# A two-layer MLP at the end of a long kernel: second layer as seven block products for eight (Strassen), and the two layers interleaved in quarters

## The edit

The first layer keeps its products, in four quarters of eight units. After each quarter comes the part of the second layer that uses its eight hidden blocks. There, two weight units (two output blocks) and two token halves form a 2 x 2 block product, which before were eight products of 128 x 128 weights and 256 tokens for each pair of hidden blocks; now they are seven, of sums and differences. GpSimd makes the four sums of weights (`add_weights`), VectorE the four sums of hidden blocks (`sum_m`); sums are rounded and rested like the weights, in "pieces" of which five have room (before: two units). Seven products go to four PSUM banks of 256 columns; ScalarE copies two partial results out of PSUM (`keep`), and VectorE combines and adds all of them into `x` (`post_...`), in 16 steps "down", four after each quarter. All second-layer matmuls have 256 columns. The normalisation of the first token half no longer runs between matmuls. The tiles for the hidden blocks hold seven 256-token tiles for each of four pairs, and other tiles moved to make room.

```diff
+def tail_steps():
+
+    for q in range(TAIL_QUARTERS):
+        for i in range(DB):
+            yield "up", q, i
+        for p in range(DB // 2):
+            yield "down", q, p
...
+        a_bank, b_bank, c_bank, d_bank = (k.ps[:, b, 0:2 * P] for b in (4, 5, 6, 7))
...
+        def produced(n):
+
+            if n < 0:
+                return DB + 2
+            kind = TAIL_STEPS[n][0]
+            return min(TAIL_PIECE[TAIL_STEPS[n]] + (2 if kind == "up" else 6), N_PIECES - 1)
+
+        def new_pieces(n):
+            return list(range(produced(n - 1) + 1, produced(n) + 1))
...
+                def down(q, p):
+                    n, base = downs["down", q, p], TAIL_PIECE["down", q, p]
+
+                    def multiply(out, piece, half, idx, start, rs=range(4)):
+                        for r in rs:
+                            if p == 0:
+                                pe.wait_ge(m_rested.sem, m_rested.at(3 * (4 * q + r) + (1 if idx == B11 else 2 if idx in (B21, B22) else 3)))
+                            at = half * HALF + r * P
+                            mm = product(pe, out, w.parts(base + piece, at, at + P), (m_hi[:, r, idx, :], m_lo[:, r, idx, :]),
+                                         start and r == 0, r == 3, skip_group_check=True)
+                        return mm
+
+                    parts = ((range(3),), (range(3, 4),)) if p == 0 else ((range(4),),)
+                    for first, (rs,) in enumerate(parts):
+                        ends = rs.stop == 4
+                        if not first:
+                            w.ready(pe, base)
+                            if n:
+                                pe.wait_ge(posted.sem, posted.at(8 * n - 6))
+                        mm = multiply(a_bank, 0, 0, B11, True, rs)
+                        if ends:
+                            mm.then_inc(made.sem, made.up())
+                        if not first:
+                            w.ready(pe, base + 1)
...
+                        if n and not first:
+                            pe.wait_ge(posted.sem, posted.at(8 * n - 1))
+                        mm = multiply(c_bank, 1, 1, T1, True, rs)
+                        if ends:
+                            mm.then_inc(w.freed.sem, w.freed.up())
+                    pe.wait_ge(copied.sem, copied.at(2 * n + 1))
+                    multiply(a_bank, 0, 1, B21, False).then_inc(w.freed.sem, w.freed.up())
+                    w.ready(pe, base + 2)
+                    pe.wait_ge(posted.sem, posted.at(8 * n + 1))
+                    multiply(b_bank, 2, 0, T3, False).then_inc(made.sem, made.up())
+
+                    def fourth():
+                        w.ready(pe, base + 3)
+                        if n:
+                            pe.wait_ge(posted.sem, posted.at(8 * n))
+                        else:
+                            pe.wait_ge(m_added.sem, m_added.at(1))
+                        multiply(d_bank, 3, 0, T4, True).then_inc(w.freed.sem, w.freed.up())
+
+                    if n + 1 == len(downs):
+                        fourth()
+                    pe.wait_ge(copied.sem, copied.at(2 * n + 2))
+                    multiply(c_bank, 2, 1, B22, False).then_inc(w.freed.sem, w.freed.up())
+                    if n + 1 < len(downs):
+                        fourth()
 
...
+                def cast_m(pair, c):
+                    q, r = divmod(pair, 4)
...
+                    if c == 0:
+                        act.wait_ge(h_done.sem, h_done.at(2 * pair + 1))
+                        act.copy(m_hi[:, r, B11, :], quads[:, pair % 2, 0, :]).then_inc(m_cast.sem, m_cast.up())
+                    elif c == 1:
+                        act.wait_ge(h_done.sem, h_done.at(2 * pair + 2))
+                        act.copy(m_hi[:, r, B21:B22 + 1, :], quads[:, pair % 2, 2:4, :]).then_inc(m_cast.sem, m_cast.up())
+                    else:
+                        act.wait_ge(m_summed.sem, m_summed.at(3 * pair + 3))
+                        act.copy(m_hi[:, r, T1:, :], tsum[:, :, :]).then_inc(m_cast.sem, m_cast.up())
+
+                def keep(to, bank, n, last_read):
+                    if n:
+                        act.wait_ge(posted.sem, posted.at(8 * (n - 1) + last_read))
+                    act.copy(to, bank).then_inc(copied.sem, copied.up())
+
...
+                for n, step in enumerate(TAIL_STEPS):
+                    kind, q, i = step
+                    pieces = new_pieces(n)
+                    if kind == "up":
+                        nth = DB * q + i
+                        for x in pieces:
+                            w.round(act, x, sums, summed)
+                        w.wait(act, TAIL_PIECE[step])
+                        if nth >= 4:
+                            act.wait_ge(m_rested.sem, m_rested.at(3 * (nth // 2 - 1)))
+                        act.activation(hid[:, nth // 2 % 2, nth % 2, :], k.ps[:, nth % 4, :], ACT.Relu).then_inc(relu_done.sem, relu_done.up())
+                        if i % 2 == 0:
...
+                        act.wait_ge(made.sem, made.at(3 * d + 1))
+                        keep(E1, a_bank, d, 4)
+                        for x in pieces[:1]:
+                            w.round(act, x, sums, summed)
+                        w.wait(act, base + 1)
+                        keep(E5, c_bank, d, 6)
+                        for x in pieces[1:]:
+                            w.round(act, x, sums, summed)
+                        if q + 1 == TAIL_QUARTERS and i:
...
+                def add_weights(step):
+                    d, u = downs[step], TAIL_UNIT[step]
...
+                    pool.tensor_tensor(S1, b[:, 0:HALF], b[:, HALF:], ALU.add).then_inc(summed.sem, summed.up())
+                    pool.wait_ge(a_in, a_full)
+                    pool.wait_ge(summed.sem, summed.at(4 * d + 1))
+                    pool.tensor_tensor(S2, S1, a[:, 0:HALF], ALU.subtract).then_inc(summed.sem, summed.up())
+                    pool.tensor_tensor(S3, a[:, 0:HALF], b[:, 0:HALF], ALU.subtract).then_inc(summed.sem, summed.up())
+                    pool.wait_ge(summed.sem, summed.at(4 * d + 2))
+                    pool.tensor_tensor(S4, a[:, HALF:], S2, ALU.subtract).then_inc(summed.sem, summed.up())
+
+                for n, (kind, q, i) in enumerate(TAIL_STEPS):
+                    if n + 1 < len(TAIL_STEPS) and TAIL_STEPS[n + 1][0] == "down":
+                        add_weights(TAIL_STEPS[n + 1])
+                    if kind == "up":
+                        nth = DB * q + i
+                        x = hid[:, nth // 2 % 2, nth % 2, :]
+                        pool.wait_ge(relu_done.sem, relu_done.at(nth + 1))
+                        pool.tensor_tensor(x, x, x, ALU.mult).then_inc(h_done.sem, h_done.up())
...
+                def rest_m(pair, c):
...
+                    dve.wait_ge(m_cast.sem, m_cast.at(3 * pair + c + 1))
+                    dve.tensor_tensor(m_lo[:, r, x, :], whole, m_hi[:, r, x, :], ALU.subtract).then_inc(m_rested.sem, m_rested.up())
+
+                def sum_m(pair):
+                    x = quads[:, pair % 2, :, :]
+                    dve.wait_ge(h_done.sem, h_done.at(2 * pair + 2))
...
+                    dve.tensor_tensor(tsum[:, 0:2, :], x[:, 1:4:2, :], x[:, 0:2, :], ALU.subtract).then_inc(m_summed.sem, m_summed.up())
+                    dve.wait_ge(m_summed.sem, m_summed.at(3 * pair + 1))
+                    dve.tensor_tensor(tsum[:, 2, :], x[:, 3, :], tsum[:, 0, :], ALU.subtract).then_inc(m_summed.sem, m_summed.up())
+                    dve.wait_ge(m_summed.sem, m_summed.at(3 * pair + 2))
+                    dve.tensor_tensor(tsum[:, 3, :], x[:, 2, :], tsum[:, 2, :], ALU.subtract).then_inc(m_summed.sem, m_summed.up())
...
+                def post_second(d, p):
+                    dve.wait_ge(made.sem, made.at(3 * d + 2))
...
+                    post(dve.tensor_tensor(U2, E1, b_bank, ALU.add))
+
+                def post_first(d, p):
+                    w.wait(dve, TAIL_PIECE["down", d // 4, p])
+                    add_x(2 * p, 0, a_bank, mlp_factor(2 * p))
...
+                    add_x(2 * p, 1, U2, mlp_factor(2 * p))
+
+                def post_third(d, p):
+                    dve.wait_ge(made.sem, made.at(3 * d + 3))
+                    post(dve.tensor_tensor(U3, E1, b_bank, ALU.add))
+
+                def post_both(d, p):
+                    dve.wait_ge(posted.sem, posted.at(8 * d + 4))
+                    b = 2 * p + 1
+                    at = k.xT[:, b, :].rearrange("p (e t) -> p e t", e=2)
+                    post(dve.scalar_tensor_tensor(at, U3.unsqueeze(1).broadcast_to([P, 2, 2 * P]), mlp_factor(b), at, ALU.mult, ALU.add))
+                    dve.wait_ge(copied.sem, copied.at(2 * d + 2))
...
+                    add_x(b, 1, E5, mlp_factor(b))
+
+                def post_fifth(d, p):
+                    w.wait(dve, TAIL_PIECE["down", d // 4, p] + (2 if d + 1 < len(downs) else 3))
+                    dve.wait_ge(posted.sem, posted.at(8 * d + 3))
```

(182 more changed lines are left out.)

193 lines of the change are left out of this document (104 added, 89 removed).

## The program it belongs to

```python
def sq_relu_mlp(h, w1, w2):
    return jnp.square(jax.nn.relu(h @ w1)) @ w2
...
        x = x + g1 * y
        x = x + g2 * sq_relu_mlp(modulate(x, norm2_g[l], sh2, sc2), w_mlp1[l], w_mlp2[l])
...
    return rmsnorm_2(x, final_norm_g)
```

## The kernel as it stood

| what | us |
|---|---|
| median of three runs (lowest, highest) | 1907.15 (1905.52, 1910.77) |
| span of the profiled execution | 1907.8 |
| TensorE matmuls busy | 1794.9 (94%) |
| VectorE busy | 996.6 (52%) |
| ScalarE busy | 652.1 (34%) |
| GpSimd busy | 350.4 (18%) |

### Profiler output for the unedited kernel

The page is one execution under the profiler, slowest core; times in us unless marked ns, Lnnn a source line. Parts: engine busy times, 40 slices in busy tenths (PEclk is TensorE's granted clock), DMA queues, the critical chain, the costliest instruction groups (busy, mean ns, idle before and its releaser), DMA issues. The chain is left out here.

```text
span 1907.8 us, 44979 instructions
## 1 busy us (share of the span) xinstructions
PE 1794.9 (94%) x19187; PEld 1327.8 (70%) x19187; DVE 996.6 (52%) x1844; ACT 652.1 (34%) x1233; POOL 350.4 (18%) x508
## 2 busy tenths in 40 slices
PE   6999989999989979999989999989998999999998
PEld 5777667777766763343357776767777787888887
DVE  7666445555467641121177865756667674323334
ACT  5455443534323222221145632021212343213421
POOL 1000054524344421101000000013222011001100
PEclk9999999999999979989999999999998999999999
DMA  6222111101149579999971213510001423332331
GB/s 228 81 92 75 58 62 42 37 31 42 53 133 366 189 290 380 409 408 407 409 267 56 67 34 126 182 56 15 25 11 62 166 90 121 99 99 89 99 99 45
DMA packets 76430, 267.18 MB, mean 140 GB/s; under 512 B 11408, under 2 KB 13840, under 8 KB 74832
## 3 DMA queue, kind: packets, MB, share of 16 engines
q1 hardware_dynamic: 65040, 236.02, 34.2%
q10 hardware_dynamic: 5616, 15.99, 2.4%
q0 software_dynamic: 5584, 12.40, 1.8%
HBM read 250.27 MB, written 21.50 MB: 142 GB/s over the span
## 5 line engine op out<-in xcount | busy, mean ns | idle before, releaser
L218 DVE TENSOR_TENSOR weights_lo<-ring,weights_hi 128x1024 fp32r<-128x1024 f32 (+1 forms) x134 | 165.7, 1239 | 146.5 <-ACT weights_hi L214 146.5
L214 ACT CAST weights_hi<-ring 128x1024 fp32r<-128x1024 f32 (+1 forms) x134 | 137.0, 1025 | 240.3 <-PE ps L244 228.4
L243 PE MATMUL ps<-wide_b_round,weights_hi 128*128 128x512 f32 (+1 forms) x368 | 135.4, 368 | 0.0
L242 PE MATMUL ps<-mlp_hi,weights_hi 128*128 128x512 f32 (+1 forms) x327 | 121.3, 371 | 1.2 <-DVE weights_lo L218 1.1
L244 PE MATMUL ps<-mlp_hi,weights_lo 128*128 128x512 f32 (+1 forms) x327 | 120.5, 368 | 0.0
L243 PE MATMUL ps<-mlp_lo,weights_hi 128*128 128x512 f32 (+1 forms) x327 | 120.4, 368 | 0.0
L242 PE MATMUL ps<-wide_a_round,weights_hi 128*128 128x512 f32 x216 | 91.7, 424 | 0.6 <-DVE wide_b_round L735 0.6
L242 PE MATMUL ps<-h_tail,weights_hi 128*128 128x512 f32 x232 | 91.4, 394 | 0.7 <-DVE weights_lo L218 0.6
L244 PE MATMUL ps<-h_tail,weights_lo 128*128 128x512 f32 x232 | 91.1, 393 | 0.0
L243 PE MATMUL ps<-h_tail_rest_round,weights_hi 128*128 128x512 f32 x232 | 90.4, 390 | 0.0
L4589 POOL TENSOR_TENSOR h_scaled<-h_scaled 128x512 f32<-128x512 f32 x32 | 33.8, 1056 | 297.9 <-ACT h_scaled L4563 297.9
(11 more groups left out here) (694 smaller groups left out, 4195.1 us busy)
## 6 DMA issues: line engine op xcount, KB each, us to landing
ring<-stream_in SPq DMA_DIRECT2D x207, 512.0 KB, 3.4
moe_ring<-stream_in SPq DMA_DIRECT2D x112, 512.0 KB
wide_b<-stream_in SPq DMA_DIRECT2D x32, 512.0 KB
w_mod<-w_mod_in ACTq DMA_DIRECT2D x24, 512.0 KB, 6.6
xT<-w_mod_in SPq DMA_DIRECT2D x16, 512.0 KB, 4.3
gates_parked<-gates_late SPq DMA_DIRECT2D x14, 256.0 KB, 2.6
na_rel<-rel_in POOLq DMA_DIRECT2D x4, 640.0 KB, 4.2
xT<-xT_in SPq DMA_DIRECT2D x4, 512.0 KB, 5.8
```

The source lines that it names most:

```text
L214: act.copy(self.hi[:, i % self.n, at:], w[:, at:]).then_inc(self.cast.sem, self.cast.up())
L218: ins = eng.tensor_tensor(self.lo[:, i % self.n, at:], self.unit(i)[0][:, at:], self.hi[:, i % self.n, at:], ALU.subtract)
L242: pe.matmul(out, left[0], right[0], start=start, stop=False, **kw)
L243: pe.matmul(out, left[0], right[1], start=False, stop=False, **kw)
```

## On the chip

The kernel now needs 1.8% more time.

The median of four runs after the change was 1941.33 us (1938.39 to 1944.87), against 1906.34 us (1903.41 to 1910.77) before: a ratio of 1.0183, 95% interval 1.0159 to 1.0207. The kernel is about 35 us slower.

A forecast was written before the change was run, and what follows sets the result against it. The prediction took TensorE to bound the MLP (busy 85.00 of 85.00 us in a stretch). Its terms, -13 products, +13 switches, +6 steps, +2 end, -1 weight buffers, sum to +7 us: 1914 us, range 1898 to 1925.

The forecast's parts named there:

- The products' gain: Second layer: 768 matmuls of 512 columns (174 us) become 1344 of 256 columns at 0.120 us (161 us), giving 13 us.
- The switch from the first layer to the second: End of each quarter: last hidden block's dependent chain, about 6 us, against 3.5 us of independent matmuls; 2.5 us lost each.
- The first quarter: First switch between the layers: 3 us more lost, where the weight sums wait for VectorE's modulation sums.
- The steps of the second layer: "Down" steps: 0.5 us lost on twelve, 1.4 on three of the last quarter; 10 us at most, 6 counted.
- the forecast's chain: Within a "down" step: third product's copy, rounding, three rests, five additions until its bank is free, about 10.5 us round.
- The end: After the last product: the first half's normalisation no longer runs between products, costing 2 us.
- The gain ahead of the MLP: Before the MLP: more weight buffers give 1 us back.
- The forecast's way to a faster time: Last block's chain better hidden, VectorE keeps up with the steps: most of the 13 us stays, 1898 us; faster given 0.27.

## Looking back

### Why the prediction was wrong

Forecast were 1914 us (1898 to 1925), 7 us more than before: 13 gained by fewer products, 13 lost where the first layer gives way to the second, 6 in the steps of the second layer, 2 at the end, 1 regained ahead of the MLP. 1941.3 us were measured. The direction (slower, given 0.48) was right, the size wrong by 27 us.

**The main cause.** GpSimd's four weight sums in each of the 16 steps slow VectorE, which is what TensorE waits for in the second layer, and make its own square of the last hidden block late. The forecast had no term for them. With the sums made in the first step only, the kernel took 1921.5 us instead of 1941.3; with GpSimd doing additions of the same size that nobody used, 1941.1. So some 20 of the 35 us are GpSimd's work as such. No run separated VectorE's delay from the late square; by TensorE's waits, those for hidden blocks fell from 11.5 to 8.0 us without the sums, those for rests of weights (what rounding leaves of them) and for additions that free a PSUM bank from 13.0 to 2.9. The rest of the loss in the profiles is 6.6 us at the end, 5.7 in the first layer and 2.4 in the second, less 1.7 ahead of the MLP.

The trace shows VectorE's delay: an addition of 128 x 256 with both tensors in SBUF took 701 ns on average, 480 with the sums left out, while the same addition with one tensor in PSUM took 476 and 477; a rest of 128 x 1024 weights 1.45 and 1.22 us. Of the 32 additions with both tensors in SBUF, the 12 that overlapped with an operation on GpSimd took 1.07 us, the other 20 took 0.48; of the 48 with one tensor in PSUM, the 28 that overlapped took 0.48 too. With two of the sums moved behind the square, a subtraction of 128 x 512 on VectorE that began 0.08 us into a GpSimd addition ended 0.57 us after it, and took 1.78 instead of 0.69 us. As far as these rows show, that is VectorE standing still for GpSimd's operation, not sharing with it. The Trainium skill, "SBUF — State Buffer", section "SBUF: two separate sides", says the same of a VectorE operation with two SBUF inputs and a GpSimd operation: whichever starts first has the shared port pair for the whole instruction. By that rule the operation with a PSUM operand goes free, and the trace agrees with its 476 and 477 ns.

**The products' gain, forecast at 13 us, was right to within 2 us.** Seven block products of 256 columns for eight were forecast at 0.120 us a matmul and run at it: 1344 x 0.120 is 161.3 us, 15 less than the 176.4 that the second layer took before. But it now took 199.6: 38 us of waits, slow clock and hand-overs stand on that gain.

**The switch from the first layer to the second, forecast at 2.5 us of wait in each quarter, was undersized: this is the first step that failed.** The later three waited about 0.8 us for a rest of weights and 3.6 us for the last hidden blocks, and cost 6 us each with the slower clock behind them. The chain was ReLU, square, sums, rounding, rest, as forecast; missing was GpSimd's queue. Its square stands behind the weight sums and began 1.9 us after the ReLU had ended:

```profile
...
1681.69 0.59 ACT L4733 ACTIVATE wide_a<-ps 128x512 f32<-128x512 f32 x1
...
1681.82 1.23 DVE L4412 TENSOR_TENSOR weights_lo<-wide_b,weights_hi 128x1024 fp32r<-128x1024 f32 x1 [2.27 <-ACT weights_hi L4406]
...
1681.92 2.27 POOL L4780 TENSOR_TENSOR wide_b<-ring,wide_b 128x512 f32<-128x512 f32 x1
...
1684.16 1.04 POOL L4789 TENSOR_TENSOR wide_a<-wide_a 128x512 f32<-128x512 f32 x1
...
1685.23 0.69 DVE L4898 TENSOR_TENSOR wide_a<-wide_a 128x512 f32<-128x512 f32 x1 [2.18 <-POOL wide_a L4789]
...
1686.93 1.05 ACT L4711 CAST mlp_hi<-wide_a 128x1024 fp32r<-128x1024 f32 x1 [1.02 <-DVE wide_a L4902]
...
1688.01 1.23 DVE L4891 TENSOR_TENSOR mlp_lo<-wide_a,mlp_hi 128x1024 fp32r<-128x1024 f32 x1 [0.56 <-ACT mlp_hi L4711]
...
1689.29 0.19 PEld L242 LDWEIGHTS ps<-mlp_hi,weights_hi 128*128 128x128 f32 x1 [3.62 <-DVE mlp_lo L4891]
...
```

Columns are start, duration, engine and line; in brackets the idle time before. The ReLU ends at 1682.28, GpSimd is in a weight sum until about 1684.16, and TensorE's weight load gets its rest at 1689.29. That weight sum was itself held up: it began 0.10 us into a rest on VectorE and took 2.27 us, where the first sum took 1.29 on average. After the wait TensorE's granted clock was at its lower level for 3.4 us, where 16 matmuls at 213 ns instead of 120 cost 1.5 us more: this was not in the forecast's sum at all. The first quarter, forecast at 3 us more, waited 2.6 us for the modulation sums and 2.9 us for rests, and TensorE's clock was at its lower level for 10.2 us. With the sums made in the first step only, the later three switches waited 2.4 us for the hidden blocks and not at all for weights: that is the forecast's 2.5, so its chain was sized rightly but for GpSimd's sums. Merely putting two sums behind the square did not help (1945.5 us), since they then held up the next operations on VectorE.

**The steps of the second layer, forecast at 6 us, came to about 10 us of waits: the second step that failed.** The steady steps waited 0.54 us on the addition that frees the third product's bank, against 0.5 forecast, and the last step of the last quarter, where the normalisation joins, 1.9 us; behind that the granted clock was at its lower level for another 3.4 us. But the second step of each quarter waited 0.9 to 2.4 us for rests of weights, which the forecast had as just in time. It took VectorE's 1.23 and 0.48 us from a stretch of the kernel before in which GpSimd was busy some 30 of 332 us; in the second layer of the last quarter it was busy 22.70 of 52. With the sums made in the first step only, VectorE's operations have the durations that the forecast used, the waits for the bank fall from 4.4 to 0.5 us in all and those for weights from 8.6 to 2.4. So the 0.5 us a step was met by luck: the forecast's chain, said to be about 10.5 us round, names operations of 1.05 + 3 x 1.23 + 5 x 0.48 = 7.1 us, and at those durations the wait all but vanished.

**The end, forecast at 2 us, cost 6.6 us: the third step that failed** (16.8 against 10.2 from the last product on). The two token halves' normalisations now follow each other, and each waits for VectorE and TensorE in turn:

```profile
...
1921.88 0.48 DVE L4909 SCALAR_TENSOR_TENSOR xT<-ps,mod,xT 128x256 f32<-128x256 f32 x1
...
1923.33 0.19 PEld L339 LDWEIGHTS ps<-wide_a,const 128*32 128x32 f32 x4 [3.24 <-DVE wide_a L334]
...
1925.32 1.22 PE L358 MATMUL ps<-wide_a,const 64*128 64x128 f32 x4 [1.35 <-DVE wide_a L352]
...
1928.17 0.19 PEld L339 LDWEIGHTS ps<-wide_a,const 128*32 128x32 f32 x4 [1.93 <-DVE wide_a L334]
...
1930.15 4.79 DVE L4994 SCALAR_TENSOR_TENSOR xT<-xT,cols,ps 128x256 f32<-128x256 f32 x12
...
```

The last addition of the products starts at 1921.88; the sum of squares of the first half runs at 1923.33, its factors are spread at 1925.32, those of the second half only start with the sum at 1928.17, and VectorE scales the last blocks from 1930.15. In the kernel before, the first half's part lay between products.

**What was right or small.** The gain ahead of the MLP, forecast at 1 us for the added weight buffers, was 1.7 us. The first layer lost 5.7 us that were partly forecast (the wait for the modulation sums) and partly not: in the later three quarters its matmuls follow at 233.3 instead of 229 ns, 2.5 us in all. This also holds with GpSimd's sums left out, so it has another cause, which stays open.

**The other side.** The forecast's way to a faster time was that the switch chain is hidden better and VectorE keeps up with the steps. With the sums made in the first step only and the fourth pair of blocks not waited for, the second layer took 174.9 us against 176.4 before: even then most of the gain was spent, on rests of weights that come late.

### What to carry to other kernels

Saving an eighth of the matmuls pays only if the sums that it asks for find idle time on an engine that nothing else depends on: here TensorE's 15 us of gain cost VectorE and GpSimd so much work in the same stretch that 38 us of waits, slow clock and hand-overs came back. Work given to GpSimd is not free for VectorE: price each VectorE operation on two SBUF tensors as if GpSimd's operation of the same moment stood in front of it, and look at what stands ahead of a short GpSimd operation on which a chain hangs. Moving that work behind it is not enough if VectorE's next operations then meet it (1945.5 us here). And when TensorE's work falls, count what the other engines must now do in the shorter time, stage by stage, and what the waits do to TensorE's clock behind them.

### What the runs showed of the hardware

An operation on VectorE with both inputs in SBUF that began during one of GpSimd's ended after it by a little less than the time it takes alone (128 x 512: 0.55 and 0.57 us after, 1.78 us in all, 0.69 alone; 128 x 256: 0.28 and 0.29 us after, 1.37 and 1.40 us in all, 0.42 alone). It goes the other way too: a sum of 128 x 512 on GpSimd that began 0.10 us into a rest of 1.23 us on VectorE ended 1.14 us after it, and took 2.27 us where the first sum took 1.29 on average. An addition on VectorE with one tensor in PSUM took 0.48 us with and without an operation on GpSimd beside it. TensorE's granted clock fell to its lower level behind the three later switches, where the engine had done 30 matmuls of 256 columns and sat idle for 0.8 and 3.6 us. In the wait of 3.6 us, 24 idle fp32 matmuls of 128 columns, 48 records and 5.52 us long, kept it at the higher level.
